# Attention steps of a two-layer encoder: the transposes of the older pair issued ahead of the new pair's scores

## The diff under test

In every step `turn_pair(p - 1)` is called before `score_pair(p)` instead of behind it. The programs of VectorE and ScalarE stay as they are: VectorE still takes the maxima of pair p first and then copies the transposes of pair p - 1.

```diff
                 for p in range(NPAIR + 2):
+                    if 1 <= p <= NPAIR:
+                        turn_pair(p - 1)
                     if p < NPAIR:
                         score_pair(p)
-                    if 1 <= p <= NPAIR:
-                        turn_pair(p - 1)
                     if p >= 2:
                         value_pair(p - 2)
```

## The computation

```python
# mixer A (only the selected keys are admitted), mixer B (causal, with decay)
logits = jnp.einsum('bqhd,bqkd->bqhk', qb, kg).astype(jnp.float32) * scale
p = jax.nn.softmax(logits, axis=-1)
return jnp.einsum('bqhk,bqkd->bqhd', p.astype(v.dtype), vg)
...
logits = jnp.einsum('bqhd,bkhd->bhqk', qb, k).astype(jnp.float32) * scale
logits = jnp.where(causal[None, None], logits + decay, -jnp.inf)
p = jax.nn.softmax(logits, axis=-1)
return jnp.einsum('bhqk,bkhd->bqhd', p.astype(v.dtype), v)
```

## Baseline

| what | value |
|---|---|
| time, median of 3 (lowest, highest) | 2118.48 us (2117.32, 2121.8) |
| the profiled execution: its time, its span | 2122.96 us, 2121.1 us |
| TensorE matmul busy | 2029.8 us, 96% |
| VectorE, ScalarE, GpSimd busy | 1107.8, 875.9, 424.8 us |
| granted TensorE clock, mean | 0.974 |
| layer 0, stretch 350 to 370 us: matmul busy, clock | 16.16 of 20 us, 0.75 |
| layer 0, each 20 us from 370 to 450 us: matmul busy, clock | 20.00 of 20 us, 1.00 |
| layer 0, 450 to 470 us: matmul busy | 18.84 of 20 us |
| layer 1, 1400 to 1420 us: matmul busy | 17.60 of 20 us |

### Its profile

The page is one execution under the profiler, slowest core; times in us unless marked ns, Lnnn a source line. Parts: engine busy times, 40 slices in busy tenths (PEclk is TensorE's granted clock), DMA queues, the critical chain, the costliest instruction groups (busy, mean ns, idle before and its releaser), DMA issues.

```text
span 2121.1 us, 44034 instructions
## 1 busy us (share of the span) xinstructions
PE 2029.8 (96%) x17217; PEld 1776.6 (84%) x17217; DVE 1107.8 (52%) x2213; ACT 875.9 (41%) x1665; POOL 424.8 (20%) x272
## 2 busy tenths in 40 slices
PE   6999998999999999999999998999999999999994
PEld 5888997668999999999998997668878888788873
DVE  4056914546443333334148905555466676766777
ACT  5234322331232222224333222332367777777764
POOL 1334340000000000000435330000052133321352
PEclk9999998999899999999999998999999999999997
DMA  9414222342463242221213321442578888888882
GB/s 327 167 59 134 88 80 80 136 161 72 158 200 115 71 114 80 81 69 59 79 59 122 99 80 60 161 139 80 182 245 288 282 263 297 276 290 280 261 301 97
DMA packets 227502, 328.36 MB, mean 155 GB/s; under 512 B 7806, under 2 KB 150796, under 8 KB 226812
## 3 DMA queue, kind: packets, MB, share of 16 engines
q1 hardware_dynamic: 219072, 303.41, 43.8%
q0 software_dynamic: 5632, 18.41, 2.6%
q10 hardware_dynamic: 2668, 4.71, 0.6%
HBM read 310.29 MB, written 26.16 MB: 159 GB/s over the span
## 4 chain that ended last, share of the span: by engine, by line
PE 89%; DVE 5%; ACT 2%; issue 2%; DMA 1%; POOL 0%; ACTq 0%; DVEq 0%; SPq 0%; POOLq 0%
PE ps L1579 18%; PE ps L1188 17%; PE ps L1542 12%; PE ps L1129 9%; PE ps L1564 5%; PE ps L1517 4%; PE ps L1036 4%; PE ps L1300 2%; PE ps L1058 2%; PE ps L1337 2%; PE ps L1501 2%; PE ps L1364 2%; PE ps L1319 1%; PE ps L1068 1%; PE ps L1482 1%
## 5 line engine op out<-in xcount | busy, mean ns | idle before, releaser
L1188 PE MATMUL ps<-hH,slotsR 128*128 128x272 f32 x1536 | 293.0, 290 | 2.1 <-ACT oT L1792 2.1
L1579 PE MATMUL ps<-hR,wR 128*128 128x272 f32 x2016 | 254.5, 289 | 1.8 <-DVE wR L2381 1.8
L1579 PEld LDWEIGHTS ps<-hR,wR 128*128 128x128 f32 x2016 | 254.2, 189 | 2.0 <-issue 2.0
L1188 PEld LDWEIGHTS ps<-hH,slotsR 128*128 128x128 f32 x1536 | 244.2, 190 | 2.8 <-issue 2.7
L1188 PE MATMUL ps<-hL,slotsR 128*128 128x272 f32 x768 | 223.3, 291 | 0.0
L2381 DVE TENSOR_TENSOR wR<-slots,wR 128x1024 fp32r<-128x1024 f32 (+1 forms) x76 | 82.4, 1085 | 247.4 <-ACT wR L1676 247.4
L1676 ACT ACTIVATE wR<-slots 128x1024 fp32r<-128x1024 f32 (+1 forms) x76 | 71.9, 948 | 284.2 <-PE ps L1579 280.9
L2521 DVE TENSOR_TENSOR w_moreR<-w_more,high 128x512 fp32r<-128x512 f32 x216 | 169.9, 846 | 25.2 <-ACT high L1899 14.3
L1899 ACT ACTIVATE high<-w_more 128x512 fp32r<-128x512 f32 x256 | 156.3, 633 | 49.1 <-PE ps L1542 25.3
L2521 DVE TENSOR_TENSOR slotsR<-slots,high 128x512 fp32r<-128x512 f32 (+1 forms) x208 | 130.9, 684 | 84.1 <-PE ps L1517 60.9
L1129 PE MATMUL ps<-slotsR,hH 128*128 128x250 f32 (+1 forms) x608 | 171.7, 282 | 0.0
(11 more groups left out here) (413 smaller groups left out, 4051.1 us busy)
## 6 DMA issues: line engine op xcount, KB each, us to landing
w_more<-in_moe_w_down SPq DMA_DIRECT2D x32, 1024.0 KB, 5.0
slots<-in_w_in SPq DMA_DIRECT2D x24, 1024.0 KB, 5.2
slots<-in_ada_w SPq DMA_DIRECT2D x19, 1024.0 KB, 7.0
slots<-in_w_in SPq DMA_DIRECT2D x18, 1000.0 KB, 5.2
slots<-in_moe_w_gate SPq DMA_DIRECT2D x16, 1024.0 KB, 5.5
slots<-in_moe_w_up SPq DMA_DIRECT2D x16, 1024.0 KB, 5.1
w_more<-in_moe_w_gate SPq DMA_DIRECT2D x16, 1024.0 KB, 5.3
w_more<-in_moe_w_up SPq DMA_DIRECT2D x16, 1024.0 KB, 5.3
```

The source lines that it names most:

```text
L1188: last = mm(ps[:, 2 * out_pair + a, 0:HALF], w[:, c], r[:, n], start=(k == i == 0), stop=(k == KD - 1 and i == 2))
L1579: last = mm(ps[:, 2 * out_pair + h, 0:HALF], wR[:, buf, a, k * P:(k + 1) * P], rhs(k, b)[:, c], start=(first and k == 0 and i == 0), stop= ...
```

## Expected

TensorE's work was taken to bound mid-attention, the scores-maxima-exponentials loop both ends. Head and tail 3.1 + 3.7 us, new waits 1.2, less 2 saved, gave +6 at most; +4.5 was taken: 2123 us, between 2119 and 2128.

## Timing with the edit

Slower: a run takes 0.81% more time than it did.

The changed kernel took 2139.5 us (median of 6 runs, 2131.57 to 2145.71) against 2122.32 us for the kernel before (median of 6): ratio 1.0081, 95% interval 1.0066 to 1.0096, about 17 us more. The profiled execution has a span of 2136.3 us, 15.2 us over the 2121.1 us of before.

What follows compares the result with a forecast made beforehand.

Steps and rivals of the forecast that it cites:

- The loop binds at both ends and the transposes add their own time there: Ends of each layer's attention: scores, maxima, exponentials set the pace; three tail steps add 0.39 us each, about 1.1 a layer.
- The head costs the first pair's transposes: Start of each layer's attention: the first transposes are paid in full, 1.97 us in layer 0, 1.1 to 2 in layer 1.
- the clock may come up sooner and win some back: Head of the attention: an earlier clock rise may recover part of the loss, so +4.5 us was taken instead of +6.
- Behind the third pair's scores, 0.6 us of new waiting for VectorE's copy of the transposes: Third step: the copy ends 2.6 us after the scores, values and pooled product cover 2.0, some 0.6 us is new waiting.
- Later steps: next to nothing: Steps after the third: narrower keys or more guests cover the transposes' waits, so next to nothing is added.
- Fewer idle weight loads at changes of operand shape, 2 us saved: Scores' weight loads, idle 12.6 us in 25 steps: 0.1 us saved in some ten steps a layer, 2 us in all.
- The rival that nearly all of the 12.6 us were real stalls: Scores' weight loads: the new order removes half of 25 us over both layers, giving 2114 us; chance of faster 0.07.
- The sum: Whole kernel: 3.1 + 3.7 us of head and tail, 1.2 of new waits, less 2: +6 at most, +4.5 taken.

## Looking back

### Why the prediction was wrong

The prediction said 2123 us, 4.5 us more, with 2119 to 2128 as its range; the kernel took 2139.5 us against 2122.32 us for the kernel before, about 17 us more. The direction was right and the size a quarter of the real one. Two steps failed: what TensorE's clock does in the head, and the later steps, which were put at next to nothing.

The main cause of the outcome: the transposes of the older pair were moved from the shadow of a serial loop (scores, maxima, exponentials, next scores) to a place in front of the scores, while VectorE's program was left in its old order. Step p is the pass p of the loop in the diff; the head is steps 0 to 2 of a layer, the tail steps 26 to 29. The attention stage grew by 16.4 us over both layers, and by steps that is 8.0 us in the first three steps of a layer, 5.2 us in steps 3, 6, ... 24, which host the row sums (TensorE products that spread the reciprocals of the softmax sums), and 2.9 us in the tail; the rest of the kernel did not slow down. With the new order in steps 3 to 25 only, and VectorE's reciprocal put ahead of the maxima, the kernel took 2118.22 us, 0.9981 of the kernel before: nothing of the loss is left. With the full new order and VectorE's program in the order reciprocal, copies, maxima, it took 2129.12 us, 1.0030 of the kernel before (1.0016 to 1.0043), and its attention stage kept 8.4 of the 16.4 us.

Point by point:

- **The loop binds at both ends and the transposes add their own time there.** Right. In the tail each step grew by 0.36 to 0.38 us, the time of two short transposes; the prediction had 0.39. It counted three steps a layer, but a fourth (26), which hosts only four short transposes of the modulation, is bound by the loop as well: 2.9 us in all instead of 2.2.
- **The head costs the first pair's transposes, 1.97 us in layer 0 and 1.1 to 2 in layer 1, and the clock may come up sooner and win some back.** This is one of the two steps that failed. The first part was nearly right: 1.9 us in step 1. But the clock went the other way. From 365 to 370 us TensorE was busy 2.27 of 5 us where it had been busy 4.61, the granted clock stayed at 0.50 until about 375 us, where in the kernel before the transposes at 367.17 us already ran at full speed (1.10 us), and the work of step 2 ran at half speed. With only the first pair's transposes moved, step 2, itself in the old order, took 6.72 and 7.13 us, against 4.13 to 6.21 us in six heads of the old order. With TensorE kept busy by unread products the head cost 2.06 us a layer more than in the old order; left to itself 4.15 and 3.84. So the clock is 3.9 us of the head's 8.0 over both layers, taken from these profiles. The old order's head alone took 11.98 to 14.07 us in six cases, 13.08 in the mean; by that mean the clock's part comes to 3.5 us, and the split is good to about 1 us a layer. The Trainium skill, page "TensorE: Matmul & The Clock Gate", Part 1, says that "the default state is throttled, and activity releases the throttle"; the clock of 0.50 with TensorE 2.27 of 5 us busy, and of 1.00 with the unread products in the same place, agrees. How soon it comes back these runs don't settle: with the new order in steps 3 to 25 only, TensorE was busy 4.57 of the same 5 us and the clock was still 0.50. For reckoning with, it means that time put into a stretch at half clock can be paid twice: once by itself (1.9 us in step 1), and once by the work behind it, which stays slow for longer (1.8 and 2.0 us in step 2 when only the first transposes were moved).
- **Behind the third pair's scores, 0.6 us of new waiting for VectorE's copy of the transposes.** The mechanism is right and shows when the clock is up: 0.59 us, ended by the copy, with TensorE kept busy by the unread products. In the changed kernel it doesn't appear, since values at half speed (1.88 us to the next product instead of 1.03) cover it. Not seen was that the same late copy also ends the wait of step 1, 0.4 us a layer.
- **Later steps: next to nothing.** This is the other step that failed. It looked at the transposes' own waits (exponentials and copy) and not at the other consumer in the step. Every third step the row sums on TensorE need a reciprocal that VectorE takes behind the new maxima. The move took the transposes out from between scores and row sums, and each of those steps grew by 0.2 to 0.4 us, 5.2 us in all. With VectorE's reciprocal put ahead of the maxima, the stage behind step 2 took 100.90 us instead of 104.25 us a layer, under the 101.53 us of the kernel before. Both facts stood in the profile before: the reciprocal at 373.09 us, behind maxima that end at 373.17 (the two overlap in the record), and the row sums that need it at 373.86.
- **Fewer idle weight loads at changes of operand shape, 2 us saved.** Too much. The idle weight loads ahead of the scores fell from 12.6 to 4.2 us in layer 0, but the steps without row sums gained nothing (+0.25 us over both layers), and with the new order in steps 3 to 25 and the early reciprocal those 23 steps took 0.44 us a layer less than before, 0.9 in all, of which it is not shown how much is the order's. The rival that nearly all of the 12.6 us were real stalls, which the new order would remove, is refuted: 8.4 us of idle time ahead of the scores went (3.2 came back ahead of the values), and the time did not fall.
- **The sum.** It carried 3.7 us for head and tail of one layer where its own terms give 1.97 + 1.1 = 3.1 at most; this slip is small beside the 5.2 us that had no term and the 3.9 us of clock that had the wrong sign.

### What to carry to other kernels

When a block moves in one engine's program, look at every producer and consumer that it used to stand between, since it was cover for each of them, and turn the partner engines' programs with it. In the first and last steps of a pipelined loop nothing hides the loop, and at the start TensorE's clock may be down as well, so that a microsecond there can cost two: keep the short path in those steps even where another order is used in the middle.

### What the runs showed of the hardware that was not expected

- Twelve unread products of 128 columns a layer, put into waits that were there anyway, held the granted clock at 1.00 through a head that otherwise ran at 0.50 to 0.81, and shortened the old order's first three steps from 12.79 and 12.98 us to 11.12 and 11.13. The whole kernel then took 0.9988 of the time before, with an interval (0.9973 to 1.0003) that still holds no gain.
- The head in the old order took 11.98 to 14.07 us in different profiles, by when the clock rose, while the rest of the stage repeated to 0.05 us in the same order.
- In the kernel before, TensorE ran the first scores of layer 0 at full speed (1.13 us for four matmuls of 512 columns) and, after a single wait of 2.33 us, the next ones at half (2.08 us). In all six kernels without unread products, in both layers, what followed this wait of 2.32 or 2.33 us ran at half speed.
